# Output projection by token tile with a smaller last piece, residual sums opened from a permuted copy, and an expert loop turned by one stage

### Which function is being tuned?

```python
# T = 256 tokens, D = 1024, 32 experts, top 4, float32
merged = gates[..., 0, :] * (y_rnn @ w_proj_rnn) + gates[..., 1, :] * (y_att @ w_proj_att)
x = x + merged @ w_out                       # output projection and residual
hf = rms_norm(x, norm_ffn_g)
logits = hf @ w_router + b_router
top_val, top_idx = lax.top_k(logits, 4); weights = softmax(top_val)
# for every expert e, on the tokens that chose it:
g = minimum(xb @ w_gate_e[e] + b_gate_e[e], 7); u = clip(xb @ w_up_e[e] + b_up_e[e], -7, 7)
y = ((u + 1) * (g * sigmoid(1.702 * g))) @ w_down_e[e] + b_down_e[e]
x = x + sum over chosen experts of weight * y
out = rms_norm(x, norm_final_g)
```

### What was edited?

The output projection goes by token tile: tile 0 in two pieces of 512 columns, tile 1 in pieces of 512, 256 and 256. Its weights come out of the common stream: the second half of `w_out` goes early into the first half of slot 1, the first half into a stream buffer, and the load of up for the first expert, which used that place, moves behind the last piece. The transposes use banks 6 and 7, and the four sums are opened from `x2p`, the copy of x with its columns permuted, after the first contraction instead of before it; so the experts' outputs are permuted as they are copied from PSUM, and the final norm permutes back. The first gather is cut in two, a shorter chain on VectorE chooses the first jobs, and the first contraction begins when the first quarter of its input is there. In the loop, the up contraction of a pair's first expert moves from the head of a pair to the end of the pair before it.

```diff
-STREAM = [(m, c) for m in MIX + ["prnn", "patt", "out"] for c in range(D // CH)]
-UNITS = ([(m, c, b) for m, c in STREAM if m != "out" for b in range(2)]
-         + [("out", c, t) for c in range(D // CH) for t in range(TT)])
+STREAM = [(m, c) for m in MIX + ["prnn", "patt"] for c in range(D // CH)]
+UNITS = [(m, c, b) for m, c in STREAM for b in range(2)]
+PIECES = [(0, 0, CH), (0, CH, CH), (1, 0, CH), (1, CH, CH // 2), (1, CH + CH // 2, CH // 2)]
...
+        turned_bank = [bank[6], bank[6], bank[7], bank[7], bank[6]]
+        low_banks = [bank[2], bank[6]]
+        out_weights = [wst[:, 0], WU[:, 0:KQ, :].rearrange("p a n -> p (a n)").rearrange("p (k n) -> p k n", k=KC)]
...
+            def out_chunk(c):
+                eng.dma_start(out_weights[c], A["w_out"][0][:, c * CH:(c + 1) * CH].rearrange("(k p) n -> p k n", p=P)
+                              ).then_inc(s[f"out_loaded_{c}"], 16)
...
                     expert_load("w_gate_e", 0, 0, slice(0, 1))
-                    expert_load("w_up_e", 1, 0, slice(0, 1))
                 if i == STREAM.index(("gr", 1)):
                     expert_load("w_gate_e", 0, 1, slice(0, 1))
+                if i == STREAM.index(("prnn", 0)):
+                    out_chunk(1)
                 if i == STREAM.index(("prnn", 1)):
...
                     expert_load("w_gate_e", 2, 0, slice(1, 2))
-                    expert_load("w_up_e", 3, 0, slice(1, 2))
-                    eng.wait_ge(s["bias_row_terms"], 13)
-                    expert_load("w_up_e", 1, 1, slice(0, 1))
-            for q in range(NQ):
-                eng.wait_ge(s["unit_done"], unit("out", 2 * q + 1) + 1)
-                expert_load("w_down_e", 4, q, slice(0, 1))
-            eng.wait_ge(s["sums_opened"], 4)
-            eng.wait_ge(s["residual_copied"], 4)
+            eng.wait_ge(s["unit_done"], unit("patt", 1) + 1)
+            out_chunk(0)
+            expert_load("w_up_e", 3, 0, slice(1, 2))
+            eng.wait_ge(s["bias_row_terms"], 13)
+            expert_load("w_up_e", 1, 1, slice(0, 1))
+            eng.wait_ge(s["unit_done"], unit("patt", 3) + 1)
+            expert_load("w_down_e", 4, 1, slice(0, 1))
+            eng.wait_ge(s["out_done"], 3)
+            expert_load("w_down_e", 4, 0, slice(0, 1))
+            eng.wait_ge(s["out_done"], len(PIECES))
+            expert_load("w_up_e", 1, 0, slice(0, 1))
+            eng.wait_ge(s["ffn_turned"], len(PIECES))
+            eng.wait_ge(s["residual_copied"], len(PIECES))
             expert_load("w_up_e", 3, 1, slice(1, 2))
...
-                    eng.activation(ys[1 - b][JB:P], ps[JB:P, :], ACT.Copy).then_inc(job["output_half_out"], 1)
-                    eng.activation(ys[b][0:JB], ps[0:JB, :], ACT.Copy).then_inc(job["output_out"], 1)
+                    eng.activation(by_step(ys[1 - b][JB:P]), columns_of(ps[JB:P, :]), ACT.Copy
+                                   ).then_inc(job["output_half_out"], 1)
+                    eng.activation(by_step(ys[b][0:JB]), columns_of(ps[0:JB, :]), ACT.Copy
+                                   ).then_inc(job["output_out"], 1)
                 sigmoid(0)
...
+            def select_first(t):
+                eng.wait_ge(s["mask_ready"], t + 1)
+                link(eng.tensor_scalar(r_gate[:, t, 0:2], r_mask[:, t, 0:2], small[:, t, 4:5], None, ALU.mult))
                 eng.wait_ge(s["slots_done"], t + 1)
-                eng.wait_ge(s["mask_ready"], t + 1)
-                eng.tensor_tensor(jcol[:, t, 0:NE], slot_place[t], r_mask[:, t, :], ALU.mult
-                                  ).then_inc(s["slot_columns_ready"], 1)
+                for b in range(2):
+                    ins = eng.tensor_scalar(sel[:, t, b * JB:(b + 1) * JB], iota_slot[:, 0:JB], slot_place[t][:, b:b + 1],
+                                            r_gate[:, t, b:b + 1], ALU.is_equal, ALU.mult)
+                return ins
             def select(t, jobs):
...
+            mix(0)
+            mix(1)
+            turned_out(1)
+            mean_square(0, "mixed", 2)
             top(0)
             choose(0)
+            mix(2)
+            select_first(0).then_inc(s["early_selection"], 1)
             mix(3)
-            slots_in(0)
-            eng.wait_ge(s["slot_columns_ready"], 1)
-            select(0, first_jobs).then_inc(s["early_selection"], 1)
-            turned_out(1)
-            mean_square(1, "mixed", 4)
+            turned_out(3)
+            eng.wait_ge(s["mixed_squared"], 4)
+            link(eng.tensor_scalar(small[:, 1, 6:7], small[:, 1, 0:1], small[:, 1, 1:2], EPS, ALU.add, ALU.add))
+            mix(4)
+            turned_out(4)
+            eng.wait_ge(s["mixed_squared"], 5)
+            eng.tensor_tensor(small[:, 1, 2:3], small[:, 1, 6:7], small[:, 1, 5:6], ALU.add).then_inc(s["mixed_ms"], 1)
             top(1)
             choose(1)
-            slots_in(1)
-            eng.wait_ge(s["slot_columns_ready"], 2)
-            select(1, first_jobs).then_inc(job["selection"], 1)
+            select_first(1).then_inc(job["selection"], 1)
             eng.wait_ge(s["ffn_norm_loaded"], 16)
-            for q in range(NQ):
-                eng.wait_ge(job["gathered_high" if q else "gathered_low"], 1)
-                input_in(q, bank[2 + q], job["input_high" if q else "input_low"])
+            eng.wait_ge(s["first_gathered"], 1)
+            input_in(0, low_banks[0], s["first_input"], 0, 2)
+            eng.wait_ge(job["gathered_low"], 1)
+            input_in(0, low_banks[1], job["input_low"], 2, 2)
+            eng.wait_ge(job["gathered_high"], 1)
+            input_in(1, bank[3], job["input_high"])
+            for t in range(TT):
+                slots_in(t)
...
-                    eng.tensor_tensor(result[:, t, part], bank[4 + 2 * t + h][:, :], gfrow[:, part], ALU.mult
-                                      ).then_inc(s["result_gained"], 1)
+                    eng.tensor_tensor(columns_of(result[:, t, part]), by_step(bank[4 + 2 * t + h][:, :]),
+                                      columns_of(gfrow[:, part]), ALU.mult).then_inc(s["result_gained"], 1)
                 mean_square(t, "result", 2 * t + 2)
                 eng.wait_ge(s["result_std"], t + 1)
...
             for n in range(4):
                 product(unit("patt", n), rhs=yaT, ready=None if n else lambda k: (s["att_ready"], k // 2 + 1))
+            def out_product(n, between={}):
+                t, lo, wide = PIECES[n]
+                c = lo // CH
+                eng.wait_ge(s[f"out_loaded_{c}"], 16)
+                if n < 2:
+                    eng.wait_ge(s["projection_out"], unit("patt", 2 + n) + 1 - unit("prnn"))
+                else:
+                    eng.wait_ge(s["mixed"], n - 1)
+                if n == 3:
+                    eng.wait_ge(s["mask_ready"], 1)
+                for k in range(KC):
+                    if k in between:
+                        between[k]()
+                    if n == 0:
+                        eng.wait_ge(s["merged"], k // 2 + 1)
+                    ins = eng.matmul(bank[n % 2][:, 0:wide], iT[:, k, t * P:(t + 1) * P],
+                                     out_weights[c][:, k, lo - c * CH:lo - c * CH + wide], start=(k == 0), stop=(k == KC - 1))
+                ins.then_inc(s["out_done"], 1)
             def turn_mixed(n):
-                c, t = divmod(n, TT)
+                t, lo, wide = PIECES[n]
...
-            product(unit("out", 1), lhsT=iT)
-            turn_mixed(0)
-            product(unit("out", 2), lhsT=iT)
-            turn_mixed(1)
-            product(unit("out", 3), lhsT=iT, between={2: lambda: turn_mixed(2), 5: logits_first})
-            eng.wait_ge(s["triangle_ready"], 2)
-            slots(0)
-            logits(1, 0)
-            turn_mixed(3)
-            open_sum(0, 0)
-            logits(1, 1)
+            def gather_two(n, t):
+                for c in range(2):
+                    ins = eng.matmul(low_banks[n][:, c * P:(c + 1) * P], x2p[:, t, (2 * n + c) * P:(2 * n + c + 1) * P],
+                                     sel[:, t, :], start=(t == 0 and c == 0), stop=(t == TT - 1), skip_group_check=True)
+                return ins
+            out_product(0)
+            out_product(1, {2: lambda: turn_mixed(0)})
+            out_product(2, {2: lambda: turn_mixed(1), 5: logits_first})
+            out_product(3, {1: slots_first, 3: lambda: turn_mixed(2)})
+            out_product(4, {3: lambda: turn_mixed(3), 5: logits_second})
+            eng.wait_ge(s["ffn_high_out"], 2)
+            logits(1, range(4, 6))
+            turn_mixed(4)
             eng.wait_ge(s["early_selection"], 1)
-            eng.wait_ge(s["residual_copied"], 3)
-            gather(0, bank[2], 0)
+            eng.wait_ge(s["residual_copied"], 2)
+            gather_two(0, 0)
+            eng.wait_ge(s["ffn_high_out"], 3)
+            logits(1, range(6, KC)).then_inc(s["logits_done"], 1)
+            gather_two(1, 0)
             gather(1, bank[3], 0)
-            open_sum(1, 0)
-            slots(1)
```

(145 more changed lines are left out.)

21 lines of the change are left out of this document (9 added, 12 removed).

### What does the profiler show before the change?

One profiled execution on the slowest core, in us unless ns is written; L12 is line 12 of the kernel. 1 busy time (PEld: TensorE's weight loads), 2 busy tenths in 40 slices (PEclk: granted clock), 3 DMA queues, 4 the chain that ended last, 5 costly groups with the idle time before them and its releaser, 6 DMA issues.

```text
span 1259.0 us, 13425 instructions
## 1 busy us (share of the span) xinstructions
PE 1173.3 (93%) x5542; PEld 583.0 (46%) x5542; DVE 289.0 (23%) x597; ACT 179.0 (14%) x351; POOL 41.8 (3%) x35
## 2 busy tenths in 40 slices
PE   7999999999999999999999989898999898998986
PEld 6588888885533334334343324243333333332322
DVE  4303657251421120211111020202021111201011
ACT  3023343100300101001010000010010101010002
POOL 1000004700000000000000000000000000000000
PEclk9999999999999999999999999999999999999999
DMA  7545732576599999999999999999999999999994
GB/s 226 204 147 187 305 131 92 200 303 243 191 401 428 427 428 427 427 429 425 428 427 428 427 428 427 428 428 427 427 427 429 426 429 427 427 428 428 427 428 195
DMA packets 55672, 452.29 MB, mean 359 GB/s; under 512 B 7972, under 2 KB 9118, under 8 KB 31038
## 3 DMA queue, kind: packets, MB, share of 16 engines
q1 hardware_dynamic: 55614, 451.42, 86.9%
HBM read 450.35 MB, written 1.06 MB: 359 GB/s over the span
## 4 chain that ended last, share of the span: by engine, by line
PE 57%; DMA 39%; DVE 2%; ACT 1%; issue 0%; SPq 0%; DVEq 0%; ACTq 0%
PE bank L1307 24%; PE bank L1124 14%; DMA arena<-in_w_down_e 14%; DMA w_gate_sb<-in_w_down_e 10%; DMA w_down_sb<-in_w_down_e 7%; DMA w_up_sb<-in_w_down_e 7%; PE bank L1132 4%; PE banks L1265 3%; PE banks L1307 3%; PE banks L1437 2%; PE bank L1437 2%; DMA w_down_sb<-in_w_out 1%; DVE arena L857 1%; DMA w_down_sb<-in_w_in 1%; PE banks L1162 0%
## 5 line engine op out<-in xcount | busy, mean ns | idle before, releaser
L1307 PE MATMUL bank<-arena 128*64 128x512 f32 x1024 | 230.2, 595 | 16.5 <-DMA arena<-in_w_up_e 7.3
L1124 PE MATMUL bank<-arena,w_down_sb 128*128 128x256 f32 x1024 | 223.9, 379 | 1.7 <-DVE arena L858 1.2
L1124 PEld LDWEIGHTS bank<-arena,w_down_sb 128*128 128x128 f32 x1024 | 193.6, 190 | 29.5 <-DVE arena L858 1.6
L1307 PEld LDWEIGHTS bank<-arena 128*64 128x64 f32 x1024 | 71.7, 137 | 156.5 <-issue 131.2
L1307 PE MATMUL bank<-w_gate_sb,arena 128*64 128x512 f32 x544 | 122.4, 596 | 11.7 <-DMA w_gate_sb<-in_w_down_e 4.7
L1307 PE MATMUL bank<-w_up_sb,arena 128*64 128x512 f32 x512 | 118.5, 610 | 14.8 <-issue 5.8
L1307 PE MATMUL bank<-w_down_sb,arena 128*64 128x512 f32 x480 | 108.0, 596 | 9.0 <-DMA w_down_sb<-in_w_up_e 3.8
L1307 PEld LDWEIGHTS bank<-w_gate_sb,arena 128*64 128x64 f32 x544 | 37.1, 137 | 87.9 <-issue 66.4
L1307 PEld LDWEIGHTS bank<-w_up_sb,arena 128*64 128x64 f32 x512 | 36.6, 140 | 88.4 <-issue 76.2
L1014 DVE TENSOR_SCALAR arena<-bank 128x512 f32<-128x512 f32 x32 | 22.1, 691 | 238.8 <-PE bank L1307 237.6
L932 DVE TENSOR_TENSOR arena<-banks,g2T 128x512 f32<-128x512 f32 x32 | 22.1, 691 | 226.1 <-PE banks L1265 226.0
(11 more groups left out here) (260 smaller groups left out, 771.4 us busy)
## 6 DMA issues: line engine op xcount, KB each, us to landing
arena<-in_w_gate_e SPq DMA_DIRECT2D x26, 2048.0 KB, 43.8
arena<-in_w_up_e SPq DMA_DIRECT2D x26, 2048.0 KB, 44.0
arena<-in_w_down_e SPq DMA_DIRECT2D x24, 2048.0 KB, 41.9
w_down_sb<-in_w_in SPq DMA_DIRECT2D x14, 2048.0 KB, 8.3
w_gate_sb<-in_w_gate_e SPq DMA_DIRECT2D x14, 2048.0 KB, 44.1
w_up_sb<-in_w_up_e SPq DMA_DIRECT2D x14, 2048.0 KB, 44.3
w_down_sb<-in_w_down_e SPq DMA_DIRECT2D x14, 2048.0 KB, 42.6
w_gate_sb<-in_w_down_e SPq DMA_DIRECT2D x14, 2048.0 KB, 41.6
```

What stands on the lines that cost most here:

```text
L1124: ins = eng.matmul(ps[:, n * T:(n + 1) * T], w[:, k, (2 * b + n) * P:(2 * b + n + 1) * P], rhs[:, k, :], start=(k == 0), stop=(k == KC - 1))
L1307: ins = eng.matmul(ps[b * JB:(b + 1) * JB, :], lhsT, w[:, h * CH:(h + 1) * CH], **flags)
```

### What were the times without the change?

| what | value |
|---|---|
| median of three runs | 1263.2 us (1262.78 to 1265.04) |
| profiled execution: its own time, its span | 1260.72 us, 1259.0 us |
| granted TensorE clock, mean | 0.996 |
| busy: PE, PEld, DVE, ACT, POOL | 1173.3, 583.0, 289.0, 179.0, 41.8 us |
| moved by DMA, mean over the span | 452.29 MB, 359 GB/s |
| chain that ended last: PE, DMA | 57%, 39% of the span |

### What was expected?

The prediction took full DMA engines (427 GB/s from 400 us) to bound the kernel, ending after the last expert half plus a short tail. 7 us earlier less 1 us of tail gave 6 us gain: 1257.0 us, range 1253.8 to 1261.2.

### Did it help?

The edit hardly moved the run time (-0.4%).

The changed kernel takes 1258.88 us, the median of nine runs (1257.42 to 1260.65), against 1263.2 us before; the ratio is 0.996, with a 95% interval of 0.9951 to 0.9969. Its profiled execution took 1259.6 us and shows a span of 1257.9 us.

What follows compares the result with a forecast made beforehand.

Steps and rivals of the forecast that it cites:

- the loop itself gives nothing: In the expert loop, TensorE's work is hidden behind the loads, so the turned loop by itself gains nothing.
- the projection would no longer wait 2.66 us for its weights: At the output projection, TensorE's wait of 2.66 us for weights goes away, bringing the up contraction forward.
- four openings of the sums: Ahead of the first contraction, four sum openings of about 0.86 us leave the way; it starts 5.5 us earlier.
- some 2 us of the router's chain: Behind the projection's small last piece, the router's chain for tile 1 stands exposed for some 2 us.
- the first half of slot 1 would be free some 7 us earlier: At the loop's start, after the up contraction's first half, that half is free some 7 us earlier, at 345 us.
- 1.5 us of it from the late columns: The late columns come after the up contraction's first half, taking about 1.5 us more out of the way.
- the loads run dry only for a moment: Behind the projection, one moved 2 MB load fits in idle time; the queue then runs dry for only a moment.
- strided copies on ScalarE, and the permuted gain: On the tail, two permuting copies and the permuted gain cost about 1 us; in the loop the copies are hidden.
- The way to the other side: Router's chain stalls TensorE until about 335 us, clock falls, late load delays stream: 1266 us; slower by over 0.2%, chance 0.05.
- The sum, 7 us less 1 us: Whole kernel: 7 us earlier, less 1 us on the tail, 6 us of gain, 1257 us.

### Why was the prediction right, and where two of its steps missed?

The main cause: the kernel ends when the last expert half has landed, the DMA engines are full from 400 us on (427 GB/s before, 426 GB/s after), and the change lets TensorE reach the first expert contraction 5.5 us earlier, which frees the weight slots earlier and so starts the unbroken stream of loads earlier. The last half lands 5.5 us earlier, the tail behind it is 1.2 us longer, and 4.4 us are left in the trace, 4.3 us in the medians (1263.2 to 1258.88 us). Leads in the traces are counted here from one mark ahead of TensorE's changed work, since the two profiled executions started 3.3 us apart. That this is a cause, and not only a coincidence in time, is shown by a run that delayed TensorE alone: four matmuls put ahead of the first contraction, with the order of the loads as changed, cost 3.0 us by the ratios. That the first and the last lead are both 5.5 us is chance: in between, the releases of the weight slots lead by 8.2, 5.4 and 3.3 us. How much the smaller last piece, the shorter chain on VectorE and the gather in two add to the 5.5 us was not tested one by one.

- The prediction said that the loop itself gives nothing, as loads set its pace. That held: with the loop turned back, which also puts its first up contraction behind the late columns (small matmuls for the table of jobs) and the openings again, the kernel lost 1.8 us by the ratios. By the trace that came once, from the first half of slot 1, the place of the first expert's up weights, being freed 5.2 us later at the loop's start; from 400 us on the loads moved 427 GB/s.
- It said that the projection would no longer wait 2.66 us for its weights. From the mark the output projection starts 2.66 us earlier. Its worth was larger than the wait in one run: with the low half of the output weights put back behind two other loads, the same wait was followed by a clock of 0.58 of full speed for 4 us, and the kernel took 1263.82 us, as much as before the change. Between the two levels, 1.2 and 2.4 GHz, that is mostly the lower one. The Trainium skill, "TensorE: Matmul & The Clock Gate", in "What's actually happening", says that the array's clock is gated by how busy TensorE has recently been, and is released by activity. That run agrees, with 0.58 behind the wait and 0.99 four microseconds later; but in the kernel before the same wait of 2.66 us was followed by 1.00, so the wait alone does not tell whether the clock falls. The mean granted clock of a whole execution was 0.993 before the change (median of 26 executions) and 0.994 with those weights put back (11), against 0.996 after the change (9). So the profiled execution before, with 0.996, lost less of the clock than most, and how much of the 4.3 us is the clock's stays open.
- It said that four openings of the sums, the matmuls that put the residual into their PSUM banks, would leave the way and some 2 us of the router's chain would then stand exposed, for a first contraction 5.5 us earlier. Measured from the mark: 5.52 us, with 1.65 us of idle TensorE between 320 and 340 us. The chain on VectorE that chooses the first tokens is what it waits for there.
- It said that the first half of slot 1 would be free some 7 us earlier, 1.5 us of it from the late columns. It was 8.2 us, so that 2.7 us came between the start of the first contraction and that release. There 1.6 us of late columns went away, and so did two costs that the prediction did not name: before, TensorE stood idle for 1.66 us ahead of the up contraction, waiting for the table of jobs, and then ran at 0.73 to 0.84 of full speed, so that its first half took 5.3 instead of 3.6 us. Against this, the rest of the gather with the counts of tokens (1.3 us) and one opening (1.06 us) now stand in that stretch.
- It said that from there the loads run dry only for a moment, so that the whole 7 us would reach the last load. This step failed: of the 8.2 us, 5.5 us reached it. The openings had been moved, not removed: three of them, 2.96 us, and the late columns now stand between the first half of the up contraction and the next expert's gate contraction. So slot 1's second half is freed only 5.4 us earlier and the next load is issued only 3.3 us earlier, and the loads run at 348 to 379 GB/s from 352 to 368 us. Without these three openings, and so with three quarters of the residual missing from the result, the kernel took 1255.88 us, 2.3 us less than the changed one by the ratios and in the trace, with the loads at 418 to 436 GB/s from 352 to 364 us. The last gap of the stream was thus taken to be the first release of slot 1; it lies two loads later.
- It said that strided copies on ScalarE, and the permuted gain, would cost about 1 us on the tail. The size held, 1.17 us, but not the engine. The copies read PSUM with a step of four elements and take 0.59 us as before; the row it went by, 1.12 us, was a copy that reads SBUF with that step. The whole cost is the gain on VectorE, four times 0.68 to 0.69 us before and 1.04 to 1.18 us after; with plain operands in that line alone, which leaves the result's columns permuted, it took 0.68 to 0.69 us and the tail 15.64 us, against 15.65 us before the change and 16.82 us after it. The Trainium skill, "Advanced Engine Details and Errata", in "SBUF Cachelines", says that SBUF has lines of 16 bytes and that an access that goes to another line each time is penalised. Four fp32 elements are 16 bytes, so the slow rows on both engines, 1.12 us on ScalarE and 1.04 to 1.18 us on VectorE, agree with it.
- The way to the other side, in which the router's chain holds TensorE until 335 us and the time is 1266 us, did not come about: TensorE was idle for 1.65 us there and its clock stayed at 1.00.

The sum, 7 us less 1 us, was thus too large, mainly by 1.5 us of the lead. That is the net of two errors: the first release came 1.2 us earlier than forecast, and behind it 2.7 us were lost that the forecast put at nothing. That the number came as near as it did owes something to luck, as these two partly cancel.

### What carries over to other kernels?

Where loads set the pace of a loop, look for the last moment at which the queue of loads runs dry ahead of it, and follow every release up to there, not only the first; here the moment lay two loads further than the prediction had it, and 2.7 of 8.2 us of lead were lost on the way. Work moved off one critical stretch is saved only if the place that it goes to has slack; here the openings went to one that had none, and with three of them left out the kernel took 2.3 us less. A permutation can be cheap on one side of a copy and dear on the other: here it cost nothing where ScalarE read PSUM with a step of 16 bytes, while rows with that step in SBUF took about half as long again or more on both engines.

### What did the runs show of the hardware that was not expected?

- A ScalarE copy of 64x512 fp32 from PSUM takes 592 ns with a step of four elements and 592 ns without one; a ScalarE copy of 128x512 from SBUF with that step takes 1.12 us, where the square of 128x512 without it takes 0.63 us.
- Waits of TensorE of the same length had different ends: 2.66 us ahead of the output projection was followed by a clock of 1.00 in the kernel before, and by 0.58 in the run with the output weights put back; 1.66 us of idle time between 344 and 348 us went with 0.84 in those 4 us and 0.73 in the next 4 us in the kernel before. What decides it stays open here.
